# A hybrid decoder trunk on one core: moved weight loads and sums, and stacked sample rows in HGRN2's value projection

## The chip, the cores and the metric

The kernel runs on one core of one Trainium2 chip. The metric is the device time of one execution in microseconds; lower is better.

## What is computed

One inference step of a four-layer decoder for two groups of tokens that share the weights: a prompt of 256 tokens and 8 samples of 8 new tokens each (64 rows), which the kernel carries as 320 columns. Layer i has the mixer i mod 3: RG-LRU, SSD (Mamba-2), HGRN2, RG-LRU; behind each mixer stands a cross-attention to 256 memory tokens. Norms are RMS norms, everything is float32.

```
# layer 1, SSD: 8 groups of 4 heads; branch 2048, state 128 per head
z, x, B, C, dt = split(h @ w_in)            # z, x: 2048; B, C: 8 x 128; dt: 32
x, B, C = silu(conv4([x B C] after conv_state))
dt = log1p(exp(dt + dt_bias)); a = -exp(a_log)
y, state = ssd(x, dt, a, B, C, state)       # decays by exp(cumsum(dt * a))
out = (norm((y + d * x) * silu(z))) @ w_out
# layer 2, HGRN2: 16 heads of 128, two heads a group
g, q, f, v = split(h @ w_in)                # 4 x 2048
q, f = silu(q), lower_bound + (1 - lower_bound) * sigmoid(f)
state_t = f_t * state_(t-1) + (1 - f_t) (x) v_t;  o_t = q_t . state_t
out = (norm(o) * silu(g)) @ w_out
```

It returns the outputs of both groups, all new states, and the new memory keys and values.

## The kernel before

**Two parts of every operand.** Float32 products are made of rounded parts: an activation is held as Hh (high) and Hl (low), a weight block as wh (high) and wl (low), and each projection adds three matmuls per tile of 128 inputs, Hh x wh, Hl x wh and Hh x wl (L775, L776 and L782 in `project`, with 320 columns). HGRN2's values are projected the other way round, tokens on the rows (`take_v`, L1277): for T = 0, 1, 2 the stationary operand is 128 tokens of Hh or Hl, and 256 value columns move through. T = 2 covers tokens 192 to 319, of which only the last 64, the samples, are used.

**The weights' way.** SyncE issues each block of 1 MB as four DMAs (`put`, L425) into `raw`, a ring of 4 blocks; a block waits on `used`, which TensorE counts up, until the block four before it has been read. ScalarE makes the high parts (L1755), half a block at a time, into a ring of 4 halves; its calls `ahead(n)` stand between its other work and wait in order for the DMA that landed and for `used`. GpSimd makes the low parts (L1728).

**Order.** Every engine has its own program in a hand-written order, tied by counting semaphores. SyncE's `ssd()` issues, for group i of 8: the block of B and C (`pair_of`), the convolution's old inputs (`hist`), the block of x, the block of z, then the small convolution rows of group i - 2 (`last_rows`) and its states' `exchange` (store the new state of one half, load the next group's into the same place, for two halves), and for i = 3 to 6 a block of the output projection (SSD_OUT). Store and exchange wait for VectorE. At i = 0 the weights of dt and the first states come in between. SyncE's `hg()` issues per group four blocks (g, q, f, v) with a state's store and load behind the second and the third.

TensorE's loop in `ssd()` projects group i and does the recurrent part of group j = i - 1 between the projections: `sums` and `sums_of_steps` (cumulated time steps, read by ScalarE's `sums_of_steps`, L1922 to L1926), `turn` (transposes, L1067), `decays`, `turn_states` (L1101), `outputs` (L1126). At i = 0, `time_steps` (L1006) turns dt's projection, which ScalarE has copied (`rows_of_steps`, L1911); VectorE then computes log1p as a chain of dependent steps (L2320 to L2335), with ScalarE's exponential before it (L1915), and after it the taps of the convolution (`conv`, L2603). `take_in` (L1932, L1933) is ScalarE's copy of a group's x, B and C. At i = 8 there is no next group, and parts of the output projection (`take_out`, L763 to L765) stand in the places of the projections.

In HGRN2 TensorE likewise works group i's projections and group j = i - 1's recurrence into each other: scores against the chunk keys hg_K (L1307), `turn_back` (L1315 to L1322), `gain` (L1336, L1337), `outputs`. ScalarE's `body` copies the values (L2140, L2141), rounds the samples' values (L2143) and copies their rows by a DMA of its own queue to the other half of the partitions (L2145); hg_v_read, counted there, frees the bank that the next group's q goes to. VectorE makes keys (L2898 to L2905), scores (L2805, L2807), the sample blocks of v (L2834, L2838), states (L2826, L2829) and the gated output.

## Time and profile before

| | us |
|---|---|
| runs of the kernel | 1973.75, 1968.73, 1968.88 (median 1968.88) |
| the profiled execution, its own time | 1967.21 |
| its span in the trace | 1965.5 |
| TensorE busy (97%) | 1903.8 |
| VectorE busy (64%) | 1253.4 |
| GpSimd busy (52%) | 1023.8 |
| ScalarE busy (47%) | 933.0 |
| DMA: packets of the main queue, share of 16 engines' span | 51.2% |

A row of a timeline has the start within the span, the duration, the engine and line, the work as output <- input with its shape, and in brackets how long the engine had stood before and what released it. Matmuls overlap: what one costs is the distance between two starts, not its duration. PEclk is the granted share of TensorE's clock.

### The profile page before, as it was taken

The numbers are of one execution on the slowest core, as the hardware profiler recorded it, in microseconds if no ns is written. First come the engines' busy times: TensorE is split into PE (matmuls) and PEld (weight loads), VectorE is DVE, ScalarE is ACT, GpSimd is POOL, SyncE is SP. The second block draws the span as 40 slices with busy tenths as digits, with TensorE's granted clock in tenths as the row PEclk, the third lists the DMA queues.
The fourth block names the chain that finished last, engine by engine and source line by source line (L and its number), as shares of the span: only waits on it lengthen the run. The fifth ranks groups of instructions, "written<-read, shape, count | busy, mean of one in ns | idle before, by whom it ended". The sixth has DMA issues, their size and how long they took to land.

```text
span 1965.5 us, 35429 instructions
## 1 busy us (share of the span) xinstructions
PE 1903.8 (97%) x13780; PEld 1724.8 (88%) x13780; DVE 1253.4 (64%) x2227; ACT 933.0 (47%) x1561; POOL 1023.8 (52%) x1253
## 2 busy tenths in 40 slices
PE   7999999999999999899999999999999999999998
PEld 6888989798888888788889999999998889999977
DVE  7888352426887788765137888878464257874552
ACT  4676532335565555443344444443343347774433
POOL 5676804136556565241346667666642347776422
PEclk9999999999999999999999999999999999999998
DMA  5444477635444454487353444445587444445860
GB/s 172 134 137 132 138 244 248 215 108 178 112 135 134 134 151 138 135 304 238 124 172 115 149 135 133 135 145 159 170 311 234 132 141 139 137 153 164 308 237 27
DMA packets 332614, 324.62 MB, mean 165 GB/s; under 512 B 19768, under 2 KB 313056, under 8 KB 332448
## 3 DMA queue, kind: packets, MB, share of 16 engines
q1 hardware_dynamic: 330944, 321.49, 51.2%
q8 instruction: 110, 1.80, 0.4%
q10 hardware_dynamic: 1504, 0.87, 0.2%
q14 instruction: 56, 0.46, 0.1%
HBM read 292.16 MB, written 29.61 MB: 164 GB/s over the span
## 4 chain that ended last, share of the span: by engine, by line
PE 69%; DVE 16%; ACT 5%; DMA 3%; issue 3%; POOL 1%; SPq 1%; ACTq 0%; DVEq 0%
PE ps L775 9%; PE ps L782 9%; PE ps L776 9%; PE ps L1481 5%; PE ps L1490 5%; DVE work L2603 3%; PE ps L1277 3%; PE ps L1546 3%; PE ps L894 3%; PE ps L763 2%; PE ps L764 2%; PE ps L765 2%; ACT wh L1755 2%; DVE work L2683 2%; PE ps L1635 1%
## 5 line engine op out<-in xcount | busy, mean ns | idle before, releaser
L1728 POOL TENSOR_TENSOR wl<-raw,wh 128x256 fp32r<-128x256 f32 x1216 | 1011.2, 869 | 838.9 <-ACT wh L1755 838.7
L1755 ACT ACTIVATE wh<-raw 128x1024 fp32r<-128x1024 f32 x304 | 311.9, 1053 | 208.1 <-PE ps L782 51.9
L775 PE MATMUL ps<-Hh,wh 128*128 128x320 f32 x1200 | 366.6, 319 | 6.9 <-ACT work L1933 4.1
L776 PE MATMUL ps<-Hl,wh 128*128 128x320 f32 x1200 | 354.8, 309 | 0.0
L775 PEld LDWEIGHTS ps<-Hh,wh 128*128 128x128 f32 x1200 | 225.7, 188 | 17.5 <-DVE work L2487 5.3
L776 PEld LDWEIGHTS ps<-Hl,wh 128*128 128x128 f32 x1200 | 226.0, 188 | 1.9
L782 PE MATMUL ps<-Hh,wl 128*128 128x320 f32 x1200 | 212.7, 314 | 0.0
L2309 DVE TENSOR_SCALAR work<-ps 128x512 f32<-128x512 f32 (+8 forms) x220 | 100.4, 474 | 153.0 <-PE ps L877 40.2
L782 PEld LDWEIGHTS ps<-Hh,wl 128*128 128x128 f32 x1200 | 185.0, 189 | 0.6
L775 PE MATMUL ps<-Oh,wh 128*128 128x320 f32 x512 | 152.2, 310 | 0.3
L776 PE MATMUL ps<-Ol,wh 128*128 128x320 f32 x512 | 151.2, 308 | 0.0
L763 PE MATMUL ps<-Oh,wh 128*128 128x320 f32 x400 | 126.7, 317 | 4.3 <-ACT work L2011 2.1
L765 PE MATMUL ps<-Oh,wl 128*128 128x320 f32 x400 | 124.1, 310 | 0.0
L764 PE MATMUL ps<-Ol,wh 128*128 128x320 f32 x400 | 124.1, 310 | 0.0
L2366 DVE TENSOR_TENSOR work<-work 128x320 f32<-128x320 f32 x80 | 43.7, 546 | 124.1 <-ACT work L2271 97.8
L1481 PE MATMUL ps<-work,raw 128*128 128x256 f32 x512 | 113.8, 379 | 0.0
L1490 PE MATMUL ps<-raw,work 128*128 128x256 f32 x512 | 113.3, 379 | 0.0
L1490 PEld LDWEIGHTS ps<-raw,work 128*128 128x128 f32 x512 | 96.8, 190 | 13.5
L1481 PEld LDWEIGHTS ps<-work,raw 128*128 128x128 f32 x512 | 96.5, 190 | 13.5
L775 PEld LDWEIGHTS ps<-Oh,wh 128*128 128x128 f32 x512 | 96.0, 187 | 1.9 <-DVE Ol L3067 1.9
L776 PEld LDWEIGHTS ps<-Ol,wh 128*128 128x128 f32 x512 | 96.1, 188 | 0.0
L763 PEld LDWEIGHTS ps<-Oh,wh 128*128 128x128 f32 x400 | 76.0, 190 | 10.8 <-issue 7.7
(444 smaller groups left out, 3836.2 us busy)
## 6 DMA issues: line engine op xcount, KB each, us to landing
raw<-rg_w_in SPq DMA_DIRECT2D x128, 256.0 KB, 3.7
raw<-hg_w_in SPq DMA_DIRECT2D x128, 256.0 KB, 4.7
raw<-ssd_w_in SPq DMA_DIRECT2D x96, 256.0 KB, 4.1
work<-cache_mem_k SPq DMA_DIRECT2D x40, 512.0 KB, 6.4
work<-cache_mem_v SPq DMA_DIRECT2D x40, 512.0 KB, 4.8
raw<-rg_w_out SPq DMA_DIRECT2D x64, 256.0 KB, 3.5
raw<-x_w_k SPq DMA_DIRECT2D x64, 256.0 KB, 3.6
raw<-x_w_v SPq DMA_DIRECT2D x64, 256.0 KB, 3.7
```

The costliest lines, as they stand in the source:

```text
L763: pe.matmul(out, high(*wi), mh, start=start, stop=False)
L764: pe.matmul(out, high(*wi), ml, start=False, stop=False)
L765: return pe.matmul(out, low(*wi), mh, start=False, stop=stop)
L775: pe.matmul(ps[:, bank, 0:n], high(half, k), mh[:, k, 0:n], start=(k == 0), stop=False)
L776: pe.matmul(ps[:, bank, 0:n], high(half, k), ml[:, k, 0:n], start=False, stop=False)
L782: mm = pe.matmul(ps[:, bank, 0:n], low(half, k), mh[:, k, 0:n], start=False, stop=(k == 7))
L894: mm = pe.matmul(ps[:, 4 + 2 * m + j, 0:NT], w, rg_u[i % 2][:, k, :], start=(k == 0), stop=(k == 1))
L1481: mm = pe.matmul(ps[:, n % 4, 0:NMEM], raw[:, block % SLOTS, k, n % 2 * P:(n % 2 + 1) * P], memh[:, k, :], start=(k == 0), stop=(k == KD - 1))
L1490: mm = pe.matmul(ps[:, bank, 256 * a:256 * a + 256], memh[:, k, a * P:(a + 1) * P], raw[:, block % SLOTS, k, :], start=(k == 0), stop=(k = ...
L1728: ins = pool.tensor_tensor(out, src, wh[:, parted(n) % HALVES, r:r + 2].bitcast(F32), ALU.subtract)
L1755: act.activation(wh[:, nx.n % HALVES], raw[:, slot, :, half * P:(half + 1) * P], ACT.Copy).then_inc(hi_ready, 1)
L2309: return ts(out, src, 1.0, None, MUL)
```

## The change

Five pieces, each a few lines in the programs of several engines.

1. **Stacked samples (HGRN2).** `hg_stack` holds, per tile of inputs, the 64 sample columns of Hh and beside them those of Hl; ScalarE and VectorE each copy one half once. For T = 2 two matmuls per tile, hg_stack x wh and hg_stack x wl, stand for the three, so rows 0 to 63 of the result hold the high part's and rows 64 to 127 the low part's product (Hl x wl is added to the sum by this). ScalarE copies the low rows to SBUF partitions 0 to 63, and VectorE's new `joined` adds the high rows from PSUM and counts hg_v_read; it stands in `keys_of` behind the first two keys. The rounding (`round_v`) moves to the next `body`, and the DMA of ScalarE's queue is gone. hg_K is repacked from 9 x 128 to 14 x 64 to make room.
2. **HGRN2's order on SyncE.** The value block of the next group goes ahead of the second store and load of states.
3. **SSD's order on SyncE.** The block of z goes ahead of dt's weights, the next block of B and C ahead of the first states; the block of B and C of group 3 goes ahead of the first exchange, and every output block ahead of the exchange of its group.
4. **SSD's first group.** ScalarE's `rows_of_steps` goes ahead of the splits; VectorE's taps 1 and 2 go between the steps of log1p; TensorE's `sums_of_steps` goes behind the first x projection of group 1.
5. **SSD's end.** `take_out(2, 1, ...)` goes ahead of the last turn, into other banks; the addition on VectorE follows.

```diff
 hg_vh = layout.enter_context(nc.sbuf_tensor("hg_vh", [P, 256], F32R))
+hg_stack = layout.enter_context(nc.sbuf_tensor("hg_stack", [P, KD, P], F32R))
 work = sb("work", [P, WORK])
...
 hg_v = c(3, 256)
-c(NB + 4, P)
+c(NB + 4 + KD, P)
 hg_kt, hg_kx = c(2, P), par[:, 3, :]
 hg_D = c(4, 72)
-hg_K = [c(9, P), c(9, P), c(9, P), c(9, P)]
+hg_K = [c(14, 64), c(14, 64), c(14, 64), c(14, 64)]
+hg_K_all, hg_K_late = [K[:, 0:9, :] for K in hg_K], [K[:, 9:14, :][:, ::-1] for K in hg_K]
 hg_att = [c(NT), c(NT)]
...
-    for i in range(GROUPS):
+    def inner(i):
         put(pair_of(w_ssd, i * P + 2 * BR, i * P + 2 * BR + 1024))
-        if i == 1:
-            store_values(1)
-        if i:
-            hist(i)
+    inner(0)
+    put(cols_of(w_ssd, BR))
+    put(cols_of(w_ssd, 0))
+    sp.wait_ge(*past("h_ready", 3 * KD))
+    sp.dma_start(wdt, w_ssd.rearrange("(k p) n -> p k n", p=P)[:, :, BR + 4096:]).then_inc(S("in_wdt"), 16)
+    hist(0)
+    inner(1)
+    load(0)
+    store_values(1)
+    for i in range(1, GROUPS):
+        if i not in (1, 3):
+            inner(i)
+        hist(i)
         put(cols_of(w_ssd, i * 256 + BR))
-        if i == 0:
-            sp.wait_ge(*past("h_ready", 3 * KD))
-            sp.dma_start(wdt, w_ssd.rearrange("(k p) n -> p k n", p=P)[:, :, BR + 4096:]).then_inc(S("in_wdt"), 16)
-            hist(0)
         put(cols_of(w_ssd, i * 256))
-        if i == 0:
-            load(0)
+        if i == 2:
+            inner(3)
+        if i in SSD_OUT:
+            out(*SSD_OUT[i])
         if i >= 2:
...
             exchange(i - 2, 1)
-        if i in SSD_OUT:
-            out(*SSD_OUT[i])
     out(2, 0)
...
         block(i + 1, 2)
+        block(i + 1, 3)
         store(i - 1, 1)
         load(i, 1)
-        block(i + 1, 3)
     block(GROUPS + 1, 0)
...
             take_bc(i, 1)
-        if i == 1:
-            sums_of_steps()
         if i == 0:
...
             take_x(i, 0)
+            sums_of_steps()
+        if not projects:
+            pe.wait_ge(*past("sd_so_ready", GROUPS - 1))
+            take_out(2, 1, 2, 0)
         if j >= 0:
...
             take_x(i, 0)
-        elif not projects:
-            take_out(2, 1, 0, 9)
         if j >= 0:
...
         else:
-            take_out(2, 0, 0, 10)
+            take_out(2, 0, 0, 9)
         if j >= 0:
...
             prompt_states(j)
+            if not projects:
+                pe.wait_ge(*past("y_added", Y_DONE[0] + 20))
             turn_pack(j)
...
         out = ps[:, gfv(i) + T // 2, 256 * (T % 2):256 * (T % 2) + 256]
+        if T == 2 and i == 0:
+            pe.wait_ge(*past("hg_stacked", 2))
         for k in range(KD):
...
                 ahead()
+            if T == 2:
+                pe.matmul(out, hg_stack[:, k, :], both(k), start=(k == 0), stop=False)
+                mm = pe.matmul(out, hg_stack[:, k, :], rest_of(k), start=False, stop=(k == KD - 1))
+                continue
             for n, (x, w) in enumerate(((Hh, both), (Hh, rest_of), (Hl, both))):
...
         for T in range(2):
-            pe.transpose(ps[:, 5, T * P:(T + 1) * P], hg_K[2 * h + T][:, 8, :], ident[:])
+            pe.transpose(ps[:, 5, T * P:(T + 1) * P], hg_K[2 * h + T][:, 8:10, :].rearrange("p a c -> p (a c)"), ident[:])
         pe.transpose(ps[:, 5, 256:384], hg_k[:, h, NT - P:NT], ident[:])
...
                     mm = pe.matmul(ps[32 * g:32 * g + 32, 4, at:at + w], q[:, h, T * P + 16 * c:T * P + 16 * c + 32],
-                                   hg_K[2 * h + T][:, c, 0:w], start=True, stop=True)
+                                   hg_K[2 * h + T][:, c:18 - c:17 - 2 * c, :] if w == P else hg_K[2 * h + T][:, c, :], start=True, stop=True)
         mm.then_inc(S("hg_raw_full"), 1)
...
             act.activation(sd_bt[:, 0:2, :], ps[:, 6, 0:256].rearrange("p (a n) -> p a n", a=2), ACT.Copy).then_inc(S("sd_bt_read"), 1)
+        if i == 0:
+            rows_of_steps()
         ahead(u + 2)
         if i == 0:
-            rows_of_steps()
             ahead(u + 3)
...
+    def round_v(i):
+        act.wait_ge(*past("hg_v_read", i + 1))
+        act.activation(hg_vh[0:64], hg_v[0:64, 2, :], ACT.Copy).then_inc(S("hg_v_high"), 1)
     def body(i):
...
         if i:
+            round_v(i - 1)
             scores_by_query(i - 1, 0)
...
         steps.did(act.activation(hg_v[:, 0:2, :], ps[:, a, :].rearrange("p (a n) -> p a n", a=2), ACT.Copy))
-        act.activation(hg_v[64:P, 2, :], ps[64:P, a + 1, 0:256], ACT.Copy).then_inc(S("hg_v_read"), 1)
-        act.wait_ge(*past("hg_v_read", i + 1))
-        steps.did(act.activation(hg_vh[64:P], hg_v[64:P, 2, :], ACT.Copy))
-        steps.sync()
-        act.dma_start(hg_v[0:64, 2, :], hg_v[64:P, 2, :]).then_inc(S("hg_v_twice"), 16)
+        act.activation(hg_v[0:64, 2, :], ps[64:P, a + 1, 0:256], ACT.Copy).then_inc(S("hg_v_low"), 1)
         ahead(b + 8)
...
+    act.wait_ge(*past("h_high", 5 * KD))
+    act.activation(hg_stack[:, :, 0:64], Hh[:, :, SEQ:NT].bitcast(F32), ACT.Copy).then_inc(S("hg_stacked"), 1)
     for i in range(GROUPS):
         body(i)
+    round_v(7)
     scores_by_query(7, 0)
...
-def log1p(e, z, s, out):
+def log1p(e, z, s, out, between=None):
...
     did(ts(out, s, 1.0 / 17, None, MUL))
-    for d in (15, 13, 11, 9, 7, 5, 3):
+    for n, d in enumerate((15, 13, 11, 9, 7, 5, 3)):
         sync()
         did(stt(out, out, 1.0 / d, s, ADD, MUL))
+        if between:
+            between(n)
     sync()
...
-    def time_steps():
+    def time_steps(between):
         wait("sd_dt_full", 1)
...
         did(ts(sd_tw[:, 0], sd_tw[:, 0], 0.0, None, MAX))
-        log1p(sd_tw[:, 1], sd_tw[:, 2], sd_tw[:, 3], sd_tw[:, 4])
+        log1p(sd_tw[:, 1], sd_tw[:, 2], sd_tw[:, 3], sd_tw[:, 4], between)
         did(tt(sd_ta[:, 0], three_(sd_tw[:, 0]), three_(sd_tw[:, 4]), ADD))
...
-    def conv(i, taps):
+    def conv(i, taps, tiles=range(4)):
         cols = (16 + i, 24 + i, 2 * i, 2 * i + 1)
...
                 sync()
-            for t in range(4):
+            for t in tiles:
                 if k == 1:
...
                     did(ins)
+    def first_taps(n):
+        if 2 <= n < 6:
+            conv(0, (n // 2,), (0, 1) if n % 2 == 0 else (2, 3))
...
             history(0)
-            time_steps()
+            time_steps(first_taps)
         else:
...
             fade(j)
-        conv(i, (1, 2))
+            conv(i, (1, 2))
         if j >= 0:
...
     turned(7)
-    add_out(u + 1, 0, 1, 0)
+    add_out(u + 1, 0, 1, 2)
     decays(7)
...
     wait("h_ready", 5 * KD)
+    copy(hg_stack[:, :, 64:P], Hl[:, :, SEQ:NT].bitcast(F32)).then_inc(S("hg_stacked"), 1)
     did(dve.memset(hg_A[:, :, 0:1], 0.0))
...
         if h == 0:
-            wait("hg_v_twice", 16 * (i + 1))
-            did(tt(hg_v[sm, 2, :], hg_v[sm, 2, :], hg_vh[sm].bitcast(F32), SUB))
+            wait("hg_v_high", i + 1)
+            did(tt(hg_v[sm, 2, :], hg_v[0:64, 2, :], hg_vh[0:64].bitcast(F32), SUB))
             sync()
...
+    def joined(i):
+        wait("hg_v_low", i + 1)
+        tt(hg_v[0:64, 2, :], hg_v[0:64, 2, :], ps[0:64, 2 * (i % 2) + 1, 0:256], ADD).then_inc(S("hg_v_read"), 1)
     def keys_of(i):
...
             k = hg_k[:, h, T * P:(T + 1) * P].rearrange("p (c s) -> p c s", s=16)
-            K = hg_K[2 * h + T].rearrange("p a (c s) -> p a c s", s=16)
+            early, late = (v[2 * h + T].rearrange("p a (c s) -> p a c s", s=16) for v in (hg_K_all, hg_K_late))
             d = hg_D[:, 2 * h + T, :].rearrange("p (a b) -> p a b", b=8)
-            did(tt(K[:, :, 0:4], k[:, 0:4].unsqueeze(1).broadcast_to([P, 9, 4, 16]), wide(d[:, :, 0:4], 16), MUL))
-            return tt(K[:, 4:9, 4:8], k[:, 4:8].unsqueeze(1).broadcast_to([P, 5, 4, 16]), wide(d[:, 4:9, 4:8], 16), MUL)
+            did(tt(early, k[:, 0:4].unsqueeze(1).broadcast_to([P, 9, 4, 16]), wide(d[:, :, 0:4], 16), MUL))
+            return tt(late, k[:, 4:8].unsqueeze(1).broadcast_to([P, 5, 4, 16]), wide(d[:, 4:9, 4:8], 16), MUL)
         did(keys(0, 0))
         did(keys(0, 1))
+        joined(i)
         wait("hg_exps", i + 1)
...
             new_state(i - 1, 1, 0)
-        if i == 0:
-            for K in hg_K:
-                did(dve.memset(K[:, 0:4, 64:P], 0.0))
         if i < GROUPS:
```

On SyncE at the start of the SSD layer (wdt is `128x8x32`, the old convolution inputs `state_ssd_conv`, x and z blocks `128x2x256`, B and C blocks `128x4x128`) the order was

```order
L425 DMA raw<-ssd_w_in 128x4x128 x4
L425 DMA raw<-ssd_w_in 128x2x256 x4
L557 DMA work<-ssd_w_in 128x8x32
L543 DMA work<-state_ssd_conv 24x128 x2
L543 DMA work<-state_ssd_conv 24x256
L425 DMA raw<-ssd_w_in 128x2x256 x4
L516 DMA work<-state_ssd 128x8x128 x2
L425 DMA raw<-ssd_w_in 128x4x128 x4
L454 DMA out_mv<-work 128x2x1024
```

and is now

```order
L428 DMA raw<-ssd_w_in 128x4x128 x4
L428 DMA raw<-ssd_w_in 128x2x256 x8
L558 DMA work<-ssd_w_in 128x8x32
L546 DMA work<-state_ssd_conv 24x128 x2
L546 DMA work<-state_ssd_conv 24x256
L428 DMA raw<-ssd_w_in 128x4x128 x4
L519 DMA work<-state_ssd 128x8x128 x2
L457 DMA out_mv<-work 128x2x1024
```

z's four DMAs moved ahead of wdt and the old inputs, and those of the next B and C ahead of the two state loads.

On SyncE in a middle group of the SSD layer, around the exchange of states (`out_ss_s`, `state_ssd`), the order was

```order
L535 DMA out_sc_p<-work 3x128
L536 DMA out_sc_s<-work 24x128
L535 DMA out_sc_p<-work 3x128
L536 DMA out_sc_s<-work 24x128
L535 DMA out_sc_p<-work 3x256
L536 DMA out_sc_s<-work 24x256
L526 DMA out_ss_s<-work 128x8x128
L522 DMA work<-state_ssd 128x8x128
L526 DMA out_ss_s<-work 128x8x128
L529 DMA out_ss_p<-work 128x2x128
L522 DMA work<-state_ssd 128x8x128
L425 DMA raw<-ssd_w_out 128x2x256 x4
```

and is now

```order
L428 DMA raw<-ssd_w_out 128x2x256 x4
L538 DMA out_sc_p<-work 3x128
L539 DMA out_sc_s<-work 24x128
L538 DMA out_sc_p<-work 3x128
L539 DMA out_sc_s<-work 24x128
L538 DMA out_sc_p<-work 3x256
L539 DMA out_sc_s<-work 24x256
L529 DMA out_ss_s<-work 128x8x128
L525 DMA work<-state_ssd 128x8x128
L529 DMA out_ss_s<-work 128x8x128
L532 DMA out_ss_p<-work 128x2x128
L525 DMA work<-state_ssd 128x8x128
```

The output block (`ssd_w_out`) moved ahead of the six small rows and both halves of the exchange.

On SyncE in HGRN2, between two groups (`out_hs_s` and `out_hs_p` store states, `state_hgrn` loads them), the order was

```order
L425 DMA raw<-hg_w_in 128x2x256 x12
L596 DMA out_hs_s<-work 128x8x128
L592 DMA work<-state_hgrn 128x8x128
L425 DMA raw<-hg_w_in 128x2x256 x4
L596 DMA out_hs_s<-work 128x8x128
L599 DMA out_hs_p<-work 128x2x128
L592 DMA work<-state_hgrn 128x8x128
L425 DMA raw<-hg_w_in 128x2x256 x12
```

and is now

```order
L428 DMA raw<-hg_w_in 128x2x256 x8
L605 DMA out_hs_s<-work 128x8x128
L601 DMA work<-state_hgrn 128x8x128
L428 DMA raw<-hg_w_in 128x2x256 x8
L605 DMA out_hs_s<-work 128x8x128
L608 DMA out_hs_p<-work 128x2x128
L601 DMA work<-state_hgrn 128x8x128
L428 DMA raw<-hg_w_in 128x2x256 x8
```

The value block, the first four of the twelve DMAs behind the second load, stands ahead of the second store now, behind the block of f.

## Rows read from the trace of the kernel before

**Rows 1.** Page, part 1: busy time, share of the span and instructions

```profile
PE 1903.8 (97%) x13780; PEld 1724.8 (88%) x13780; DVE 1253.4 (64%) x2227; ACT 933.0 (47%) x1561; POOL 1023.8 (52%) x1253
```

**Rows 2.** TensorE's waits, whole run: us in total, times, longest

```profile
PE ps L775 <- ACT work L1933: 4.1, 3, 2.3
...
PE ps L1067 <- DVE work L2704: 2.7, 1, 2.7
PE ps L1277 <- POOL wl L1728: 2.6, 5, 0.8
...
PE ps L1336 <- DVE work L2829: 2.4, 2, 1.8
...
PE ps L1006 <- ACT work L1911: 2.2, 1, 2.2
...
PE ps L1067 <- DVE work L2628: 1.8, 1, 1.8
```

**Rows 3.** Windows behind L1006: busy us (count) per engine, granted clock, DMA share

```profile
462.00:466.00 4.00, 4.00 (x22) 4.00 (x23) 1.99 (x4) 0.00 (x0) 4.00 (x7) 0.73 1.07 350
466.00:470.00 4.00, 4.00 (x25) 4.00 (x25) 2.56 (x4) 3.38 (x6) 2.96 (x5) 0.84 0.96 297
```

**Rows 4.** TensorE's timeline, HGRN2: start, us, line, work [idle, releaser]

```profile
1116.24 0.28 PE L1277 MATMUL ps<-wl,Hh 128*128 128x256 f32 x1
...
1118.88 0.28 PE L1277 MATMUL ps<-wh,Hl 128*128 128x256 f32 x1
...
1138.13 0.31 PE L775 MATMUL ps<-Hh,wh 128*128 128x320 f32 x1
```

**Rows 5.** SyncE's timeline, HGRN2, the same group

```profile
1101.45 6.79 SPq L425 DMA_DIRECT2D raw<-hg_w_in  x12
```

**Rows 6.** ScalarE's timeline, HGRN2: the same group, and the layer's end

```profile
1108.63 2.01 ACT L1755 ACTIVATE wh<-raw 128x1024 fp32r<-128x1024 f32 x2 [6.12 <-DMA raw<-hg_w_in]
...
1378.48 1.06 ACT L1755 ACTIVATE wh<-raw 128x1024 fp32r<-128x1024 f32 x1 [10.43 <-DMA raw<-hg_w_out]
```

**Rows 7.** VectorE's and GpSimd's timelines, HGRN2, keys of that group

```profile
1132.32 0.49 DVE L2899 TENSOR_TENSOR work<-work 128x320 f32<-128x320 f32 x1
...
1136.93 1.03 DVE L2899 TENSOR_TENSOR work<-work 128x320 f32<-128x320 f32 x1
...
1132.94 7.78 POOL L1728 TENSOR_TENSOR wl<-raw,wh 128x256 fp32r<-128x256 f32 x8 [6.47 <-ACT wh L1755]
```

**Rows 8.** VectorE's waits, HGRN2 (1029 to 1410)

```profile
DVE work L2805 <- PE ps L1322: 12.4, 7, 2.2
```

**Rows 9.** ScalarE's timeline, SSD layer

```profile
459.50 2.00 ACT L1755 ACTIVATE wh<-raw 128x1024 fp32r<-128x1024 f32 x2 [10.11 <-DMA raw<-ssd_w_in]
...
466.11 1.06 ACT L1755 ACTIVATE wh<-raw 128x1024 fp32r<-128x1024 f32 x1 [4.28 <-DMA raw<-ssd_w_in]
...
538.33 1.06 ACT L1755 ACTIVATE wh<-raw 128x1024 fp32r<-128x1024 f32 x1 [1.82 <-DMA raw<-ssd_w_in]
...
579.13 1.06 ACT L1755 ACTIVATE wh<-raw 128x1024 fp32r<-128x1024 f32 x1 [2.55 <-DMA raw<-ssd_w_out]
```

**Rows 10.** VectorE's timeline, SSD layer, time steps and first convolution

```profile
471.18 4.59 DVE L2331 SCALAR_TENSOR_TENSOR work<-work 128x96 f32<-128x96 f32 x7
...
478.23 7.25 DVE L2603 SCALAR_TENSOR_TENSOR work<-work,par 128x344 f32<-128x344 f32 x12
```

**Rows 11.** SyncE's timeline, SSD layer, third exchange of states

```profile
593.63 1.90 SPq L425 DMA_DIRECT2D raw<-ssd_w_in  x4
...
601.60 0.39 SPq L526 DMA_DIRECT2D out_ss_s<-work  x1
...
610.99 0.38 SPq L522 DMA_DIRECT2D work<-state_ssd  x1
```

**Rows 12.** TensorE's timeline, SSD layer, the same group

```profile
605.28 0.32 PE L775 MATMUL ps<-Hh,wh 128*128 128x320 f32 x1
...
625.84 1.36 PE L1101 MATMUL ps<-ident,work 128*128 128x128 f32 x11
```

More of the change, by code:

```diff
@@ L153, in trunk @@
                            ("sn_full", "xs_full"), ("sn_read", "xs_read"), ("ssq_full", "xt_full"), ("v_read", "xt_read"),
[L154 removed]
+                           ("vm_ready", "xw_ready"), ("v_high", "y_done"), ("v_low", "z_sig"), ("stacked", "z_read"),
+                           ("raw_full", "raw_full"), ("raw_read", "raw_read")):
             shared["hg_" + hgrn] = ("sd_" + ssd_, 1, GROUPS)
```

1 line of the change is left out of this document (removed).

## The prediction

> **What bounds the kernel now.** I read the page first. TensorE is busy for 1903.8 us [rows 1] of a profiled execution that took 1967.21 us (span 1965.5, table above), so only two things can shorten this kernel: fewer matmuls, or fewer of the roughly 60 us in which TensorE stands or runs slowly. The runs shown have their median at 1968.88, 1.7 above the profiled one; I sum against 1967.2 and add 1.7 at the end. About 0.3%, 5.9 us, is what a measurement of this kernel can tell from no change.
>
> Next I read what TensorE waits for [rows 2]. The long waits that the change can touch stand in two layers: in the SSD layer L775 behind ScalarE's L1933, L1006 behind L1911, L1067 behind VectorE's L2628 and later L2704; in the HGRN2 layer L1277 behind GpSimd's low parts of weights, and L1336 behind VectorE's L2829. Then I asked what the engine named had itself been doing, and what the granted clock did after the wait.
>
> **The value projection.** Two neighbouring matmuls of L1277 start 0.12 us apart (1116.24 to 1118.88 is 22 steps) [rows 4]. For the samples the change issues 16 instead of 24 in each of 8 groups: 8 x 0.12 = 0.96 us a group. TensorE is the pace of this layer, since each group starts the next one's projections without a gap but for the waits above; so 7 groups give 7 x 0.96 = **-6.7**. I leave the eighth out: after its projection only the short tail of the layer is left, in which VectorE already makes L1336 wait. The Trainium skill ("TensorE: Matmul & The Clock Gate", section on 56 against 53.3 ns) puts a warm matmul's distance at its columns over 2.4 GHz plus about 2.5 ns, 109 ns here; the term by that would be -6.1, and I keep the row.
>
> What it adds: VectorE's `joined`, 64x256 with one operand in PSUM, once a group. The nearest row is L2899, 0.49 us for 320 columns and 1.03 where it ran slower [rows 7]; I take 0.49. Group by group VectorE stands 12.4 / 7 = 1.8 us before L2805 [rows 8]; TensorE coming 0.96 us sooner and 0.49 more work leave 0.3 us of that, so I cost it at nothing, with little to spare. `joined` also replaces ScalarE's copy as the signal that frees the PSUM bank for the next group's query projection. It stands behind the second key product, which ends at 1132.8, and the first query matmul is at 1138.13 [rows 4, 7]: about 5 us of cover. ScalarE loses a DMA issue, and its rounding moves into the next group, where it precedes the same reader as before. The two stacking copies come once, while the first four projections run; I take 0, at most 1 us. The repacked keys move the same elements.
>
> **The HGRN2 weight order.** The splits that hold L1277 back: GpSimd waits for ScalarE's high part, and ScalarE stood 6.12 us for the DMA [rows 6], which SyncE issued only at 1101.45, together with the next two blocks [rows 5], since a state store and load stood in front. The store waits for VectorE; the block waits only for its ring slot, free since TensorE was done with the previous group's values. Moved ahead of them it lands before ScalarE is free. The DMAs it passes issue when their own wait ends, as before. L1277's 2.6 us in 5 waits go, but for the last group's (about 0.7, which ends in the tail): **-1.9**. At the layer's end the same move brings the last output block; there ScalarE stood 10.43 us for `hg_w_out` [rows 6] with the square of group 7 queued behind, on which VectorE and then L1336 (1.8 us [rows 2]) depend: **-1.9**.
>
> **Start of the SSD layer.** Before: ScalarE holds L1911 behind two splits that stood 10.11 us for z0's weights [rows 9]; TensorE's L1006 waits 2.2 us for it [rows 2], and then the granted clock falls: 0.73 and 0.84 in two stretches of 4 us [rows 3], so 4 x 0.27 + 4 x 0.16 = 1.7 us of work lost, at the lower of its two levels (1.2 GHz) in between. The change issues z0 before the small loads and lets L1911 go first, so each of the two moves alone removes the wait; with no idle before it I take the clock's stretch as gone too. The time steps' chain on VectorE starts when ScalarE's next split (466.11, 4.28 us for bc1's DMA and for the used slot [rows 9]) and the exponential behind it are done; both come about 3.1 us sooner. Taps 1 and 2 then go into the chain: 8 of L2603's 12 operations, 0.60 each, into four gaps of seven dependent steps of 0.66 [rows 10]. Such a gap holds at least 1.2 us now, so the chain grows by 2.2 to 3.4 and the block behind it shrinks by 4.8: 1.4 to 2.6 gained, and I take 1.4. Turn(0) is released 4.5 us sooner, where TensorE alone would come 3.9 sooner. Bounds: 2.2 (the clock still falls) to 5.7 (the whole wait of 1.8 [rows 2] goes too). The sums of the steps now stand right before turn(0) and go through ScalarE, which was free there: **-4.5**.
>
> **SSD groups 2 and 3.** L775 waits 4.1 us in 3 [rows 2] for ScalarE's take_in, which is queued behind splits that stood for bc3 and for the first output block [rows 9]. Both blocks now precede the state exchange, whose issue depends on VectorE. The longest is 2.3; I take the two long ones, 3.9 together, and leave 0.2 to the third: **-3.9**.
>
> **SSD end.** L1067's wait for L2704, 2.7 us [rows 2], gets 24 matmuls of 320 columns in front of it (24 x 0.12 x 320/256 = 3.6 us). VectorE, though, has the same chain to finish, and the decays behind the turn wait for it now. Between 0 and 2.7; I take **-1.0**, nearer to nothing since VectorE loses no work there.
>
> Sum: 6.7 + 1.9 + 1.9 + 4.5 + 3.9 + 1.0 = 19.9; 1967.2 - 19.9 = 1947.3, and 1.7 above it **1949.0**.
>
> **Rivals.**
> *VectorE becomes the pace of HGRN2* (15%). For it: the 0.3 us left above. L2899 takes 0.49 us while GpSimd stands and 1.03 while it works (from 1132.94 on) [rows 7], and weights that land sooner move GpSimd's work onto other VectorE operations: two such operations more a group cost 1.1 us, 7 x about 1 = 7: 1956. Against: operations now in GpSimd's way come free as well. The Trainium skill ("SBUF — State Buffer", section on who interferes with whom) says a VectorE instruction with two SBUF inputs contends with a GpSimd one that reads SBUF; these rows agree, 0.49 against 1.03, and by its rule `joined`, which reads PSUM, escapes.
>
> *The clock falls elsewhere* (10%): two new stretches at 1.7, after turn(0) and after the decays: 1952.4.
>
> *The state exchange is late* (5%). In groups 4 to 6 it now stands behind an output block that must wait for its slot, free at 605.28. Then 1.9 for the block, about as much for the six small rows, and 9.4 from first store to second load [rows 11]: issue at 618.5 instead of 610.99, some 4 us to land, and TensorE reads states at 625.84 [rows 12]: 3 us to spare. Lost, plus 3 a group: 1958.
>
> *GpSimd itself is late, not the DMA* (7%): the stalls at L1277 stay and some of the matmuls' saving waits with them: 1953. Against it: GpSimd's stand before these splits.
>
> *Slower* (3%): `joined` is late. If VectorE reaches it over 5 us later than now, TensorE waits at the query projection, in a loop, since VectorE's next group starts from TensorE's. At 5 us a group over the cover, 7 x 5 = 35: 1984; it needs 9 us of delay to pass 1968.9 by 5.9, while VectorE comes 0.5 later by the rows.
>
> **Numbers.** 60% for the sum as worked; 37% for the four rivals that each still end below 1963; I count 5% for two of them meeting, which gives no change. Faster 0.92, same 0.05, slower 0.03. Range: low with the eighth group and its wait (1.7), all of the SSD end and its clock (3.4) and the start's bound (1.2): 1942.7, and 2 for clock stretches that go with idle not listed: 1941. High: VectorE's and the clock's rival together, 1959.4.
>
> **What would show it.** After: L1277's follow-up 128 matmuls in 8 groups at 0.12 us for the samples; no GpSimd wait before them; no wait at L1006 and a granted clock of 1.0 behind it; no L1933 waits over 1 us; a wait of about 1 us at turn(0); at the SSD end, L1067's wait replaced by one at the decays. I am wrong if VectorE is hardly idle in HGRN2 and TensorE waits for the keys or `joined`, or if a state load is what TensorE waits for in SSD groups 4 to 6.

## The result, and the profile after

The changed kernel takes 1960.45 us (median; 1959.27 to 1963.92 over 5 runs), the kernel before 1970.87 beside it: a ratio of 0.9943, 95% interval 0.9929 to 0.9957. It is faster by 10.4 us between the medians (0.57% by the ratio), where 19.9 were forecast. The sign is right, and the time lies 1.05 us above the upper end of the range.

Part 1 of the page of the changed kernel has the same TensorE time as [rows 1], though 64 matmuls fewer are issued:

```profile
PE 1903.9 (97%) x13716; PEld 1725.4 (88%) x13716; DVE 1269.7 (65%) x2232; ACT 929.4 (47%) x1562; POOL 1024.9 (52%) x1253
```

So in this pair of profiles what the matmuls saved was spent again inside TensorE's own time, part of it behind HGRN2, where no line differs (*The base*, below). TensorE's waits over the whole run (us in total, times, longest) show which waits went and which came, against [rows 2]:

```profile
PE ps L1076 <- ACT work L1943: 4.1, 1, 4.1
...
PE ps L1095 <- DVE work L2663: 2.5, 1, 2.5
...
PE ps L1022 <- DVE work L2607: 0.8, 1, 0.8
```

Gone, as forecast: L1006 for dt's rows (2.2 us), L775 for ScalarE's take_in (the old L1933), L1277 for GpSimd's low parts, L1336 for the state. But the first `turn` (L1076, L1067 before) stands 4.1 us, where 1.8 stood before, the sums of the steps (L1022) now wait 0.8 us for VectorE's chain, and the decays (L1095) have taken over the wait of the last turn.

**HGRN2 did what was forecast.** From the first value matmul of group 0 to that of group 7 the trace of before reads 1032.86 to 1340.35, 307.5 us; the changed one 1035.64 to 1332.23, 296.6. TensorE's timeline at the third group still has 0.12 us between starts (23 steps from 1116.10 to 1118.86), and no wait stands ahead of it:

```profile
1116.10 0.28 PE L1294 MATMUL ps<-wh,Hh 128*128 128x256 f32 x1
...
1118.86 0.28 PE L1294 MATMUL ps<-wh,Hl 128*128 128x256 f32 x1
```

VectorE's two large waits for TensorE in before were the one ahead of the scores (12.4 us in 7, [rows 8]) and one ahead of the last state, 40.0 us together. The first row below is that second one, from the same view as [rows 8]; the second row is the same line in the changed kernel (1031 to 1400), where the wait ahead of the scores is gone. So 20.6 of the 40.0 us are left:

```profile
DVE work L2815 <- PE ps L1326: 27.6, 9, 6.2
```

```profile
DVE work L2844 <- PE ps L1343: 20.6, 9, 5.0
```

In VectorE's timeline there `joined` (L2918) takes 0.40 us between two operations of about 1.0:

```profile
1133.26 1.02 DVE L2932 TENSOR_TENSOR work<-work 128x320 f32<-128x320 f32 x1
1134.21 0.40 DVE L2918 TENSOR_TENSOR work<-work,ps 64x256 f32<-64x256 f32 x1
1134.54 1.03 DVE L2938 TENSOR_TENSOR work<-work 128x640 f32<-128x640 f32 x1
```

**The SSD layer lost what it won, in this pair of profiles.** Windows of the changed kernel over the layer's four parts: up to the first wait of group 2, up to the wait at 598.5, the middle groups, the end (busy us and count per engine, granted clock, DMA share, GB/s):

```profile
447.94:515.90 67.96, 62.68 (x453) 57.72 (x453) 55.13 (x93) 35.96 (x57) 48.51 (x61) 0.95 0.46 134
515.90:598.50 82.60, 80.84 (x583) 70.95 (x583) 74.44 (x138) 47.75 (x79) 45.10 (x51) 1.00 0.49 142
598.50:779.80 181.30, 178.25 (x1272) 161.90 (x1272) 139.22 (x245) 101.09 (x160) 109.35 (x126) 0.98 0.48 141
779.80:843.80 64.00, 56.69 (x345) 49.55 (x345) 45.90 (x94) 22.18 (x41) 15.57 (x19) 0.89 0.44 132
```

The same four parts of before took 68.13, 86.50, 179.90 and 59.60 us at a clock of 0.97, 1.00, 0.99 and 0.97. Only the second part is shorter, by 3.9: the two L1933 waits. The first gains 0.2 instead of 4.5, and the last is 4.4 longer. Windows of 4 us behind the two waits show where the clock stood at its lower level (1.2 of 2.4 GHz):

```profile
486.00:490.00 4.00, 0.55 (x3) 0.58 (x4) 2.00 (x5) 3.87 (x9) 0.00 (x0) 0.51 0.00 0
490.00:494.00 4.00, 4.00 (x24) 3.66 (x23) 3.12 (x6) 1.63 (x3) 3.62 (x6) 0.64 0.00 0
...
793.00:797.00 4.00, 3.14 (x14) 3.11 (x15) 3.88 (x9) 0.24 (x1) 2.77 (x4) 0.53 0.50 132
797.00:801.00 4.00, 4.00 (x17) 3.66 (x17) 3.60 (x14) 2.22 (x5) 0.00 (x0) 0.50 1.05 335
801.00:805.00 4.00, 4.00 (x21) 3.99 (x21) 2.78 (x6) 0.75 (x3) 0.00 (x0) 0.69 0.02 8
```

In before's profile the windows from 486 to 494 were at 1.00, and the clock fell at 462 to 470 instead [rows 3], and to 0.82 and 0.76 from 789 to 797. The layer's old order does not by itself keep the clock up at the first turn: in the profile of HGRN2's pieces alone (below), the windows from 486 to 494 read 0.71 and 0.50.

**Why the first turn did not move.** ScalarE's timeline of before, then of the changed kernel: L1954 and L1971 are the sigmoids behind the last tap of the convolution, then the table for the exponentials is loaded, then come the five readings of the steps' sums, whose last one lets the turn start (489.43 and 489.45).

```profile
485.51 1.07 ACT L1954 ACTIVATE work<-work 128x1024 f32<-128x1024 f32 x1 [8.86 <-DVE work L2603]
486.48 0.41 ACT L1955 ACTIVATE work<-work 128x256 f32<-128x256 f32 x1
486.91 1.28 ACT L2055 ACT_TABLE_LOAD   x1
...
489.13 0.20 ACT L1926 ACTIVATE work<-ps 128x32 f32<-128x32 f32 x1
```

```profile
485.55 1.06 ACT L1971 ACTIVATE work<-work 128x1024 f32<-128x1024 f32 x1 [8.26 <-DVE work L2627]
486.51 0.40 ACT L1972 ACTIVATE work<-work 128x256 f32<-128x256 f32 x1
486.93 1.28 ACT L2073 ACT_TABLE_LOAD   x1
...
489.15 0.20 ACT L1943 ACTIVATE work<-ps 128x32 f32<-128x32 f32 x1
```

The two agree within 0.04 us. So VectorE's last tap came at the same time in both, although its chain could start earlier. Counted from the layer's first matmul (447.07 and 447.94), the turn comes at 42.4 us in before and at 41.5 in the changed kernel; in the three other profiles with the layer's old order (HGRN2's pieces alone, the stack alone, the order alone, below) it comes at 41.3 to 41.8. So the moves at the layer's start brought the turn nothing that these profiles can show. VectorE's timeline of the changed kernel says why: the first step of the chain, two copies of 64x16, stands 6.75 us.

```profile
461.22 6.75 DVE L2331 TENSOR_SCALAR smallc<-smallc 64x16 f32<-64x16 f32 x2 [5.25 <-PE ps L1015]
...
472.07 2.03 DVE L2627 SCALAR_TENSOR_TENSOR work<-work,par 128x344 f32<-128x344 f32 x2
...
483.48 2.04 DVE L2627 SCALAR_TENSOR_TENSOR work<-work,par 128x344 f32<-128x344 f32 x4
```

In before the same two took 1.32 us together. ScalarE's exponential, which the rest of the chain needs, came at 468.58 instead of 467.07, before and after:

```profile
467.07 0.27 ACT L1915 ACTIVATE work<-work 128x96 f32<-128x96 f32 x1
```

```profile
468.58 0.28 ACT L1932 ACTIVATE work<-work 128x96 f32<-128x96 f32 x1 [6.83 <-DVE work L2600]
```

Beside the copies runs GpSimd. Its timeline in before had a break at 458.5, since z0's splits waited for their DMA; with z0's block sent earlier it is one row of 28 until 467.7, and the first copy ends with it (at 467.77):

```profile
446.15 12.37 POOL L1728 TENSOR_TENSOR wl<-raw,wh 128x256 fp32r<-128x256 f32 x16 [35.11 <-ACT wh L1755]
460.64 5.56 POOL L1728 TENSOR_TENSOR wl<-raw,wh 128x256 fp32r<-128x256 f32 x8 [2.12 <-ACT wh L1755]
```

```profile
447.02 20.72 POOL L1745 TENSOR_TENSOR wl<-raw,wh 128x256 fp32r<-128x256 f32 x28 [35.11 <-ACT wh L1772]
```

Also, a tap between the steps of log1p takes about 1.0 us beside GpSimd, against 0.5 in the block of four at 483.48 beside an idle GpSimd.

### The profile page after: what moved, and what is told of

It is laid out like the page before. It is cut to its first block, busy times and chain, and to the rows that moved or that the text cites. A ratio compares the mean times of both kernels' runs of the same rounds, so it can differ in the third digit from the quotient of the medians.

```text
span 1960.4 us, 35303 instructions
## 1 busy us (share of the span) xinstructions
PE 1903.9 (97%) x13716; PEld 1725.4 (88%) x13716; DVE 1269.7 (65%) x2232; ACT 929.4 (47%) x1562; POOL 1024.9 (52%) x1253
## 4 chain that ended last, share of the span: by engine, by line
PE 69%; DVE 19%; ACT 7%; issue 4%; DMA 0%; ACTq 0%; DVEq 0%; SPq 0%
PE ps L791 9%; PE ps L784 9%; PE ps L785 9%; PE ps L1498 5%; PE ps L1507 5%; DVE work L2627 3%; PE ps L1563 3%; ACT wh L1772 3%; PE ps L1294 2%; DVE work L2495 2%; PE ps L772 2%; PE ps L773 2%; PE ps L774 2%; PE ps L903 2%; DVE work L2711 2%
## 5 line engine op out<-in xcount | busy, mean ns | idle before, releaser
L791 PE MATMUL ps<-Hh,wl 128*128 128x320 f32 x1200 | 212.2, 313 | 0.0
L791 PEld LDWEIGHTS ps<-Hh,wl 128*128 128x128 f32 x1200 | 184.3, 188 | 0.7 <-POOL wl L1745 0.2
```

The costliest lines, as they stand in the source:

```text
L791: mm = pe.matmul(ps[:, bank, 0:n], low(half, k), mh[:, k, 0:n], start=False, stop=(k == 7))
```

## The experiments

There were two theories at the outset. A: HGRN2's pieces give the whole gain; the SSD pieces give none, because the first turn hangs on VectorE and ScalarE and not on TensorE, and because the waits that remain bring the clock down. B differs from run to run, for example that the pieces help each other, or that the turn's wait can be filled or moved.

**HGRN2's pieces alone, and the SSD pieces alone.** The first has pieces 1 and 2 on the kernel before, the second pieces 3 to 5 on it; the core of each:

```diff
+                        if T == 2:
+                            pe.matmul(out, hg_stack[:, k, :], both(k), start=(k == 0), stop=False)
...
                     block(i + 1, 2)
+                    block(i + 1, 3)
                     store(i - 1, 1)
```

> The kernel before with the HGRN2 pieces alone (stacked samples, repacked keys, the value block ahead of the second state exchange); the SSD layer is as before. Theory A (the HGRN2 pieces work as forecast, everything lost was lost in the SSD layer): in the changed kernel seven group periods sum to 296.6 us against 307.5 before, so 11 us faster than before, ratio about 0.9945, as fast as the whole change; periods of 43.2 us; the SSD layer's waits as before. Rival B (half of the gain in HGRN2 was eaten there too, and the SSD pieces gave the rest): 5 to 6 us faster, ratio 0.997.

```diff
+                inner(0)
+                put(cols_of(w_ssd, BR))
+                put(cols_of(w_ssd, 0))
...
                         take_x(i, 0)
+                        sums_of_steps()
```

> The kernel before with the SSD pieces alone (order of the weight blocks, first group, end); HGRN2 is as before. Theory A: the two waits for take_in go (-3.9 us), but the turn of group 0 is where it was, the wait there is 4 us with the clock at half behind it, and the end of the layer loses by the clock: all in all between 1 us faster and 3 us slower than before, ratio 0.9995 to 1.0015; PE at half clock for some 25 to 30 us of the run against 10. Rival B (my forecast for these pieces): 9 us faster, ratio 0.995, turn of group 0 4 us earlier than before.

HGRN2's pieces alone take 1960.09 us, 0.9947 (0.9924 to 0.9971); the SSD pieces alone 1972.59, 0.9999 (0.9984 to 1.0014). Theory A holds in that HGRN2 gives all of the gain that can be seen. The traces agree: from its first projection to its last output matmul, HGRN2 takes 411.7 us in before and 414.1 with the SSD pieces alone, and 399.5 to 400.5 in the ten kernels of this document that have both its pieces. With the SSD pieces alone the copies of 64x16 stand 6.76 us too, and the turn waits 4.1.

**The end of the SSD layer undone.**

```diff
-                        take_out(2, 1, 2, 0)
                     if j >= 0:
                         turn(j)
...
+                    elif not projects:
+                        take_out(2, 1, 0, 9)
```

> The changed kernel with the SSD layer's end as before (the output projection's second half behind the last turn, the additions in their old place). Theory A (the end's move traded a wait for a longer one at half clock: in the changed kernel 13.6 us at half clock behind 793 us against 3.4 before): 2.5 to 4.5 us faster than the changed kernel, ratio to before about 0.992, wait at the last turn back at 2.7 us. Rival B (the clock falls behind whatever wait stands there): within 1 us of the changed kernel, ratio 0.9945.

1957.81 us, 0.993 (0.9906 to 0.9954), which the intervals do not part from the changed kernel. The turn's 2.7 us are back, the decays' 2.5 are gone: the move changed the place of the wait, hardly its length.

**x(1,1) put ahead of the first turn**, to fill its 4.1 us.

```diff
+                        take_x(i, 1)
                     if j >= 0:
                         turn(j)
...
-                    if projects:
+                    if projects and i != 1:
                         take_x(i, 1)
```

> The changed kernel with the second x projection of group 1 (24 matmuls, 3.5 us) ahead of the first turn, behind the sums of the steps. Theory A (TensorE's 4.1 us wait there is for ScalarE's sums, which stand behind its sigmoids, so the turn itself cannot come earlier; work put in front fills the wait and keeps the clock up): the turn stays at 489.4, the clock stays at 1.0 there, 3 to 6 us faster than the changed kernel, ratio to before about 0.992. Rival B (the wait only moves to the transposes of the states, which need VectorE's and ScalarE's decays): the same wait there, within 1 us of the changed kernel.

1962.35 us, 0.9947 (0.9934 to 0.996): no gain. The wait at the turn is gone, but TensorE then has nothing in hand behind it. Its waits from 484 to 504, and a window:

```profile
PE ps L784 <- ACT work L1951: 2.1, 1, 2.1
...
PE ps L1110 <- ACT work L1993: 0.6, 1, 0.6
PE ps L1110 <- DVE work L2684: 0.6, 1, 0.6
```

```profile
500.00:504.00 4.00, 2.22 (x8) 2.22 (x9) 3.58 (x5) 3.98 (x8) 3.53 (x5) 0.54 0.00 0
```

So the work taken from the next stretch left a wait there: what is short is the release of the turn, not TensorE's work. The run does not show this cleanly, since the clock had fallen inside the filling work already (0.83 and 0.74 from 484 to 492, behind the 0.8 us at the sums).

**The copies out of the way**, behind `pack(0)`; and the same with the taps behind log1p as before the change.

```diff
-                    for h in range(2):
-                        did(copy(dcol[64 * h:64 * h + 64, :], ...))
...
                     pack(i)
+                    if i == 0:
+                        for h in range(2):
+                            did(copy(dcol[64 * h:64 * h + 64, :], ...))
```

> The changed kernel with VectorE's two 64x16 copies (of the coefficients d) moved out of the time steps, behind the packing of group 0. In the changed kernel the first of them stood 6.55 us, until GpSimd's row of 27 operations was done. Theory A (the copy is one delay, but the taps between the steps of log1p wait for ScalarE's first tap at 472 anyway, and run at 1.05 us each beside GpSimd): the time steps begin 6 us sooner, the first tap stays at 472, the last tap and the turn of group 0 stay within 0.7 us of 485.5 and 489.4; no faster than the changed kernel. Rival B (the copy is what held the turn): last tap by 480, turn by 484, 4 to 8 us faster than the changed kernel, ratio to before 0.991.

```diff
-                        time_steps(first_taps)
+                        time_steps()
...
-                        conv(i, (1, 2))
+                    conv(i, (1, 2))
```

> As the one before (copies moved), and the taps no longer between the steps of log1p but all behind it, as before the change. Theory A (with the chain's start no longer held up, log1p is done when the first tap comes, and putting the taps between its steps costs time): last tap at about 483.3, turn at about 487.2, 2 us sooner than in the changed kernel, 1 to 4 us faster. Rival B (the interleaving saves VectorE's latencies, as the forecast had it): last tap at 486 or later, turn at 490, slower than the changed kernel by 1 us.

1959.63 us, 0.9938 (0.992 to 0.9955), and 1961.77, 0.9943 (0.9928 to 0.9958). The turn came 40.8 and 40.9 us behind the stage's start instead of 41.5. So it was not these copies in particular: VectorE's next operation with all its inputs in SBUF now stood until GpSimd's row ended. Its timeline in the first of the two:

```profile
459.55 0.26 DVE L2596 TENSOR_TENSOR work<-ps,smallc 128x96 f32<-128x96 f32 x1 [5.25 <-PE ps L1015]
459.84 6.35 DVE L2598 SCALAR_TENSOR_TENSOR work<-work 128x96 f32<-128x96 f32 x1
```

The 128x96 step takes 0.26 us in the changed kernel, 6.35 here, and again ends with the row. Where the taps stand made no difference that can be seen.

**The stack alone, and the order of the value block alone.** The first cut is against HGRN2's pieces alone, the second against the kernel before.

```diff
-                    block(i + 1, 3)
                     store(i - 1, 1)
                     load(i, 1)
+                    block(i + 1, 3)
```

> The kernel before with the stacked samples and repacked keys alone; the order of weights on SyncE as before, SSD as before. Theory A (each piece of HGRN2 saves its own): groups of 43.7 to 44.0 us, 0.96 a group from the matmuls, GpSimd's waits at the values as before, 6 to 8 us faster than before, ratio 0.9965. Rival B (without the earlier value block the weights' way sets the pace and the saved matmuls turn into waits for GpSimd): waits of 1 to 2 us in each group, less than 3 us faster.

```diff
                     block(i + 1, 2)
+                    block(i + 1, 3)
                     store(i - 1, 1)
                     load(i, 1)
-                    block(i + 1, 3)
```

> The kernel before with HGRN2's value block ahead of the second state exchange alone. Theory A: no waits for GpSimd's low parts at the values, nor at the layer's end; groups of 44.2 us; 3.5 to 5 us faster than before, ratio 0.998. Rival B (the visible waits only move, to the state's load or to another block): less than 1.5 us faster.

The stack alone is slower than before: 1975.3 us, 1.002 (1.0008 to 1.0032). The order alone gives 1965.48, 0.9959 (0.9943 to 0.9974), more than expected. Added up they would be 0.998; together they are 0.9947, a difference about as wide as the three intervals allow, so it is the waits that carry the reading. Fewer matmuls make TensorE reach the next values sooner, and without the earlier block it waits for their low parts in full. TensorE's waits with the stack alone:

```profile
PE ps L1286 <- POOL wl L1737: 8.1, 5, 2.1
...
PE ps L1345 <- DVE work L2843: 5.3, 3, 4.0
```

Before these were 2.6 and 2.4 [rows 2]. The 5.5 and 2.9 us more are of the size of what 64 matmuls less save. That HGRN2 is even longer than before in this profile, by 6.6 us (418.3), goes with the clock: 0.99 over the 310 us from the values of group 0 to those of group 7 and 0.96 over the 86 behind them, where before's profile has 1.00 in both.

**A break in GpSimd's row.** In the changed kernel GpSimd waits, ahead of the second half of z0, until VectorE's absolute value is done.

```diff
+                if n == MIX_AT[1] + 5:
+                    pool.wait_ge(*past("sd_dt_abs", 1))
                 low(n)
```

> The changed kernel, with GpSimd waiting before the low parts of z0's second half until VectorE has the absolute value in the time steps (a break in its row of 28 operations, near 462). Theory A (an unbroken row of GpSimd shuts VectorE out of SBUF operations until the row ends; any break lets it in, and once in it alternates): VectorE's first 64x16 copy takes below 1.5 us instead of 6.55; the time steps start some 5 us sooner; the turn still follows the last tap at about 485 with ScalarE's sums behind it, within 1 us of the changed kernel. Rival B (a break lets in one operation only): the copy is short, but a later operation of the chain stands until GpSimd's row ends near 468.

1957.05 us, 0.9918 (0.9895 to 0.9942). VectorE's and GpSimd's timelines:

```profile
461.95 1.18 DVE L2333 TENSOR_SCALAR smallc<-smallc 64x16 f32<-64x16 f32 x2 [5.25 <-PE ps L1015]
```

```profile
447.75 15.15 POOL L1745 TENSOR_TENSOR wl<-raw,wh 128x256 fp32r<-128x256 f32 x20 [35.11 <-ACT wh L1774]
463.79 16.04 POOL L1745 TENSOR_TENSOR wl<-raw,wh 128x256 fp32r<-128x256 f32 x20 [0.89 <-DVE work L2602]
```

The first copy again ends with GpSimd's row (462.92 against 462.90), but the row ends 4.8 us sooner: the two copies take 1.18 instead of 6.75 us. Beside the second row VectorE is not shut out; its operations end one by one with GpSimd's, 0.53 to 0.77 us each. The turn comes 38.9 us behind the stage's start instead of 41.5, with a wait of 2.5 instead of 4.1. That settles the first part of the cause: a pause of 0.89 us on GpSimd was worth 2.6 us on the path. In the time of the whole run it is not parted from the changed kernel, since the two intervals overlap.

**GpSimd held until the step sizes are done**, with the copies late and the taps in their old place; the same with the end of the layer undone; and that with TensorE's `sums_of_steps` back ahead of `take_x(1, 0)`.

```diff
+                if n == MIX_AT[1] + 5:
+                    pool.wait_ge(*past("sd_dta", 1))
                 low(n)
```

> The changed kernel with the copies moved, the taps behind log1p, and GpSimd waiting before z0's second half until the time steps' chain is done. Theory A (GpSimd's row is what takes the start's gain: it stops the chain and makes each tap 1.05 instead of 0.6 us): chain done by 469, last tap by 480, turn by 485.5 (4 us sooner than in the changed kernel), the wait there below 1.5 us, the clock at 1.0 behind it; 4 to 8 us faster than the changed kernel, ratio to before 0.990 to 0.992. Rival B (TensorE then waits as long for the low parts of z0): a wait of 3 us or more for GpSimd near 470, no gain.

> As the one before, with the SSD layer's end as before the change. Theory A (the end's move costs by the clock, 1 to 3 us in the mean): 1 to 3 us faster than the one before, ratio to before about 0.9895. Rival B (what the end loses does not depend on the order there): within 1 us of the one before.

```diff
+                    if i == 1:
+                        sums_of_steps()
                     if i == 0:
                         time_steps()
                     if i == 1:
                         take_x(i, 0)
-                        sums_of_steps()
```

> The version before it (GpSimd waits for the finished step sizes, both copies of dcol late, taps behind the logarithm, the end of the SSD layer as before the change) with one edit: TensorE makes the running sums of the time steps ahead of x(1,0), where they stood before the change, since their rows are now done at 468. Theory A (turn(0) hung on ScalarE's sums, and these on TensorE's place for them): TensorE comes to turn(0) at about 486.7 on its own, or 38.6 us behind the start of the stage, and finds the sums read; the wait of 1.26 us there falls to under 0.3, and the run takes 1951 to 1955 us, a ratio of 0.990 to 0.992. Rival B (the wait moves again, to turn_states or the x of the second group, as in the run with x(1,1) ahead of turn(0)): the turn has no wait, but a wait of 1 us or more comes within the next 15 us, and the time stays at 1955 to 1958.

1959.7 us, 0.9933 (0.991 to 0.9956); 1955.39, 0.9919 (0.9893 to 0.9946); 1955.68, 0.9914 (0.9898 to 0.993). In the first of them the chain is done at 468 and the turn still waits 1.3, because TensorE makes the sums only at 485, behind x(1,0). The last run shows the wait gone: the turn starts 38.7 us behind the stage's start with no wait, and the clock stays up. TensorE's timeline, and two windows:

```profile
483.38 0.28 PE L1026 MATMUL ps<-work,s_later 64*64 64x32 f32 x2
487.23 0.60 PE L1076 MATMUL ps<-ident,work 128*128 128x128 f32 x4
```

```profile
484.00:488.00 4.00, 4.00 (x32) 3.99 (x31) 1.14 (x3) 1.70 (x5) 4.00 (x6) 1.00 0.83 247
488.00:492.00 4.00, 3.75 (x31) 3.25 (x29) 3.87 (x10) 1.33 (x2) 3.94 (x7) 1.00 0.05 17
```

The mechanism expected there is shown, and the ratio is the one expected; the time is 0.7 us above its bracket, and the ratio's interval overlaps that of the run before it. Holding GpSimd so long costs TensorE 1.2 to 1.3 us at L791 for the low parts. This version's interval (0.9898 to 0.993) and the changed kernel's (0.9929 to 0.9957) overlap by a hair: it is probably some 0.3% faster, and no run parts it from the break alone. All four versions of this group beat the kernel before.

## Why the prediction was right and wrong

By its own terms, against the two profiles:

| term | forecast | measured, one profile against one |
|---|---|---|
| matmuls of the value projection, 7 groups | -6.7 | -8.3 |
| waits at L1277 | -1.9 | -2.6 |
| HGRN2's tail | -1.9 | -0.6 |
| start of the SSD layer | -4.5 | -0.2 |
| SSD groups 2 and 3 | -3.9 | -3.9 |
| middle SSD groups | 0 | +1.4 |
| SSD end | -1.0 | +4.4 |

The SSD rows of this table are less firm than they look, since the granted clock differs from profile to profile. The profiles of all the kernels here give a wider comparison, in us between the starts of the turns; old and new are the order of that stretch, and the number of kernels stands in brackets:

| stretch of the SSD layer | old order | new order |
|---|---|---|
| first matmul to second turn | 77.9 to 79.3 (4) | 77.9 to 78.3 (3) |
| second to fourth turn | 88.6 to 90.9 (4) | 84.6 to 86.2 (10) |
| fourth to seventh turn | 137.8 to 140.8 (4) | 137.8 to 140.9 (10) |
| seventh turn to HGRN2's first projection | 256.9 to 259.6, mean 257.7 (7) | 257.8 to 261.9, mean 259.8 (7) |

So what the first table measured for the start and for groups 2 and 3 stands. The middle's +1.4 is not the change's, and the moved end costs about 2 us in the mean (0.9 by the shortest of each), not 4.4.

- **HGRN2: right.** The layer is 11.3 us shorter, where 10.5 were forecast (its first projections lost 0.2). The 10.9 us between the values of groups 0 and 7 hold the five waits of before, 2.6 in sum; the last of them (0.75) I had counted to the tail. The other 8.3 are 1.2 a group, where 0.96 was forecast: in the sixth group the samples' own stretch is 1.0 shorter (1.95 us against 2.96), and the remaining 0.2 I cannot place. The tail's two waits (2.4) are gone, but two new ones of 0.5 and 0.6 came, and the clock fell there in this profile. That the two pieces need each other (1.002, 0.9959, together 0.9947) I had not seen: I summed them as if independent, and the sum held only because both were made.
- **VectorE's pace in HGRN2, the first rival: did not come, but came nearer.** The slack was misread: the 1.8 us a group are the wait ahead of the scores alone, and the larger one ahead of the last state (27.6 us in 9) was left out. Of the 40.0 us together 20.6 are left, none of it ahead of the scores. TensorE waits for VectorE 0.6 and 0.5 us in the whole layer. `joined` cost 0.40 in each of the eight groups, where 0.49 was taken.
- **State exchange late, GpSimd late, `joined` late: did not come.** No state load and no GpSimd wait stands in TensorE's list.
- **SSD groups 2 and 3: right.** The term is exact in this pair of profiles; that it is exact to 0.1 is luck, since the same stretch varies by 1.5 us and more within either order.
- **Start of the SSD layer: the step that failed.** The step said "Turn(0) is released 4.5 us sooner", and priced VectorE's chain as if it ran alone, with its start "about 3.1 us sooner". The exponential in that chain came 1.5 us later. Two things were wrong. First the releaser: I took L2628 on VectorE from [rows 2], done about a microsecond before the turn started, though the turn also waits for ScalarE's sums, whose last reading ends at 489.33 and the turn starts at 489.43. A releaser that has been done for a while is not the one. In both profiles that reading is queued behind the sigmoids, and so behind the late last tap; where the tap came early (GpSimd held), TensorE's late sums held the turn for 1.3 us by themselves. Second, the move of z0's block that I counted as a gain closes the break in GpSimd's row, and VectorE pays 6.55 us for one copy. The wait at L1006 (2.2) did go, but the time came back at the turn, as 4.1. The mechanism is shown in the traces: a break of 0.89 us in GpSimd's row takes 2.6 off the path, and with GpSimd held longer and the sums moved as well the wait is 0.
- **SSD end: wrong in sign.** "VectorE loses no work there" was right and beside the point: the decays wait for the same chain (2.5 us instead of 2.7), and in this profile the clock stands at 0.50 to 0.69 for 12 us behind it. Undoing it moves the wait back; the times of the two runs that undo it are lower, but within the intervals. So the wait's mere shift is shown; a loss of about 2 us is what the profiles show in the mean, and the times do not confirm it.
- **The clock.** The rival "the clock falls elsewhere" came true in this profile at both places that it named, at more than its price of 1.7 each: by the forecast's own reckoning the windows above come to 3.4 us behind the turn and 5.1 behind the decays. But behind the turn it also fell with the layer's old order (0.71 and 0.50 above), so the place is not the change's alone. From the mean granted clock of each run, (1 - clock) x time is 20.4 us a run in the changed kernel's 5 runs, and 15.1 in 55 runs of before: 5.3 us more, where I had booked 1.7 less. The same quantity is 11.4 with HGRN2's pieces alone, 19.1 with the SSD pieces alone, and 14.0 in the last version. The run-to-run spread is as large (0.987 to 0.996 in runs of before), so it is a mean, and why one wait of 1 to 4 us brings the clock down and another doesn't stays open.
- **The base.** I summed against a profiled execution that happened to be short: behind HGRN2's last output matmul, where no line differs, it took 543.8 us, and the profiles of the 13 other kernels 547.1 to 548.2. Median against median I then added 1.7, but the runs beside the changed kernel had a median of 1970.87, 2.0 above the one I used.

So of the 11.5 us between forecast and result 2.0 are the base, and 9.5 are terms that came short. In the two profiles the start (4.3), the middle (1.4) and the end (5.4) of the SSD layer fell short by 11.1, and HGRN2 gave 0.8 more: 10.3, which agrees with the 9.5 of the medians to 0.8 us. That agreement is partly luck: by the wider comparison the middle has no share and the end about 3, which leaves some 3 us of the 9.5 to no term. That is as much as the medians of before differ between the five sets of runs (1970.87 to 1973.70).

## What to carry to other kernels

Before crediting a wait that goes, find which of the several releasers came last, by its end and not by its name, and follow that engine's queue back; a term for the others is worth nothing. A block of weights sent earlier also fills the engine that splits it, and the gaps so closed may be the ones in which a neighbour gets its turn. Two edits that relieve the two sides of one loop should be priced together: one of them alone may lose, as the stack did here. And a stage's time in one profile against one other is no measure of a change of a few microseconds: compare the stage in every profile that has the same order there.

## What the runs showed of the hardware

A 64x16 copy on VectorE, 0.18 us when GpSimd idles (0.36 for the two, at 483.99 in the run with the copies late), stood 6.55 us beside GpSimd's row of 28, and ended within 0.03 us of the row's end. The Trainium skill ("SBUF — State Buffer", section "Who interferes with whom") calls the port pair that VectorE and GpSimd share an exclusive lock, and says that beside VectorE's two-port modes the one that issues first has the pair for its whole instruction. The runs agree that one engine can shut the other out, but one GpSimd instruction lasts 0.74 us here (20.72 / 28), and nine of them began while VectorE stood. In before, and beside the second row of the run with the break, VectorE got its turn behind every single one. What makes the difference no run here shows; shown is only that ending the row ends the block.

The lower clock follows waits of 1 to 4 us in some runs and not in others: behind the 1.8 us at the first turn the clock stayed at 1.00 in the profile of before, and behind the 2.5 at the decays it was 0.50 for a window of 4 us. It can also fall without a wait: with the order alone, TensorE waits for nothing from 1200 to 1260 in HGRN2, and the clock falls in the second of these windows, behind a stretch (1238 to 1242) in which matmuls of 8 to 128 columns stand between the projection's:

```profile
1237.00:1241.00 4.00, 4.00 (x31) 3.81 (x31) 3.66 (x5) 0.65 (x1) 4.00 (x5) 1.00 1.12 352
1241.00:1245.00 4.00, 4.00 (x22) 3.81 (x22) 1.12 (x3) 0.44 (x1) 4.00 (x7) 0.67 0.65 206
```

So not every loss of clock can be laid to a wait.
